# Expert down-projections: the low part of a weight tile written in two VectorE operations of 1024 columns instead of four of 512

## The chip, the cores and the metric

The kernel runs on one core of one Trainium2 chip. The metric is the device time in microseconds (us) of one launch; the times below are of whole launches, and the profile is of one more launch.

## The reference, cut to what matters

Two transformer blocks run one after the other on 256 tokens of width 2048. Each ends in a layer of 16384 experts. A token chooses 128 of them (8 heads, 16 each), and the outputs of the chosen ones are weighted and summed:

```python
u = u_emb[expert]
a = jax.nn.gelu(jnp.einsum('thkd,td->thk', u, xb).astype(jnp.float32), approximate=False)
coef = (g * a).astype(xb.dtype)
return jnp.einsum('thk,thkd->td', coef, v_emb[expert])
```

All tables and results are float32, and the second line of products (`v_emb`, the down-projection) is the part that this case is about.

## The kernel before

The kernel does the expert layers densely. The up-projection (stages `u1`, `u2`) multiplies all tokens with all 16384 rows of the table `u`. The down-projection (stages `v1`, `v2`, one for each block) multiplies a matrix of coefficients, mostly zeros, with the table `v`. A stage works through 128 weight tiles. Tile i of `v` is 128 rows (one for each partition) of 2048 columns, cut into four quarters c = 0 to 3 of 512 columns.

TensorE multiplies in the format fp32r, which keeps fewer bits than float32, so that each number is split into a high and a low part, and a product is made of three: high by high, high by low, low by high. The path of a weight tile is this:

- SyncE starts two DMAs of 512 KB into a half each of `raw` (`load_down`, line 1745). `raw` has four halves, room for two tiles. A half is free again once both of its quarters have been subtracted: SyncE waits for `lo_ready` (line 1748).
- ScalarE casts a quarter of `raw` into `w_hi` (`split`, line 2141), once the half has landed and once TensorE has used that same quarter of the tile before (`quarter_used`, line 2140), since `w_hi` and `w_lo` have room for one tile only. It counts `hi_ready` up by one.
- VectorE subtracts: `w_lo` = `raw` - `w_hi` for that quarter (`low`, lines 2463 to 2468). It waits for `hi_ready` of this quarter and counts `lo_ready` up by one.
- TensorE waits for `lo_ready` of this quarter and then multiplies (`out_tile`, lines 524 to 536). Quarters 0 and 1 take six matmuls of 512 columns each (lines 533 to 535 for both halves of the tokens), quarters 2 and 3 take three each, 18 in a tile. The last of a quarter counts `quarter_used` up.

For the half of the tokens that quarters 2 and 3 leave out, the few rows that are wanted are gathered by GpSimd (line 2422) and multiplied in 32 groups of 16 small matmuls a stage (`quad`, line 545), each after one tile, nearly every fourth (`QUADS_AFTER`).

The order on VectorE in a tile is the function `lows` (line 833): the low part of the coefficients (line 835, after ScalarE's line 659), the transpose of one activation tile for two tiles later (line 831), and then the four subtractions. In stage `v1`, VectorE also does steps of two generators that prepare tables for the second block (`dve_s5_tables`, `dve_s5_inputs`), one step ahead of a tile's `lows`. Each engine runs its instructions in the order in which they are written; the waits are on semaphores.

Of the kernel before, what the change touches and what calls it, by code (L numbers as in the profile page):

```python
# [8 lines left out]
F32 = mybir.dt.float32  # L9
# [3 lines left out]
ALU = mybir.AluOpType  # L13
# [96 lines left out]
def build_two_blocks(nc, a):  # L110
# [3 lines left out]
    with ExitStack() as ctx:  # L114
        def sb(name, shape, dt=F32):
            return ctx.enter_context(nc.sbuf_tensor("sb_" + name, shape, dt))

        def sem(name):
            return ctx.enter_context(nc.semaphore(name))
# [5 lines left out]
        w_hi = sb("w_hi", [P, 4, 512], F32R)  # L125
        w_lo = sb("w_lo", [P, 4, 512], F32R)
        raw = sb("raw", [P, 4, 1024])
# [178 lines left out]
        hi_ready, lo_ready = sem("hi_ready"), sem("lo_ready")  # L306
# [395 lines left out]
        def dve_experts(dve, blk, link, root_of, low, stage):  # L702
# [120 lines left out]
            b = base[f"v{blk}"]  # L823

            def turn_tile(i, k):

                slot, n = (k // 4) % 2, k % 4
                if n == 0:
                    dve.wait_ge(acts_loaded[slot], (i - k) * 2 + (256 * (blk - 1) + 16))
                blocks = acts_blocks[slot].rearrange("p (g m) -> p g m", g=8)[:, :, 32 * n:32 * n + 32]  # L830
                dve.transpose(turned_acts[:, k % 2, :].rearrange("p (g x) -> p g x", g=8), blocks).then_inc(acts_turned, 1)  # L831

            def lows(i, k, turn=True):
                dve.wait_ge(c_hi, i + (128 * (blk - 1) + 1))
                dve.tensor_tensor(act_hl[:, k % 2, T:2 * T], gate_e[:, i, :], act_hl[:, k % 2, 0:T].bitcast(F32), ALU.subtract).then_inc(c_lo, 1)
                if turn:
                    turn_tile(i + 2, (k + 2) % 8)
                low(i + b, (b + k) % 2)

            def make_indices():  # L840

# [34 lines left out]
            def step(i):  # L876
                lows(i, i % 8, i < 126)
                next(indices, None)
                for q in QUADS_AFTER[i]:
                    place(q)  # L880
# [2033 lines left out]
```

## Time and profile before

| | us |
|---|---|
| median of 3 launches | 4000.11 |
| lowest, highest | 3993.66, 4000.45 |
| the profiled launch, its own time | 3994.13 |
| span of the profiled launch | 3992.0 |
| stage `v1`, in the profile | 1421.7 to 2085 |
| stage `v2`, in the profile | 3340 to 3970 |

The profile gives each engine's busy time: PE is TensorE's matmuls, PEld its weight loads (which overlap them), DVE is VectorE, ACT is ScalarE, POOL is GpSimd, SP is SyncE. A matmul's record is longer than the distance to the next, since they are pipelined, so distances are read from the starts. Times of rows are counted from the span's start. A name such as `sb_w_lo<-sb_raw,sb_w_hi` is what is written and what is read.

### The profile page before, as it was taken

The numbers are of one execution on the slowest core, as the hardware profiler recorded it, in microseconds if no ns is written. First come the engines' busy times: TensorE is split into PE (matmuls) and PEld (weight loads), VectorE is DVE, ScalarE is ACT, GpSimd is POOL, SyncE is SP. The second block draws the span as 40 slices with busy tenths as digits, with TensorE's granted clock in tenths as the row PEclk, the third lists the DMA queues.
The fourth block names the chain that finished last, engine by engine and source line by source line (L and its number), as shares of the span: only waits on it lengthen the run. The fifth ranks groups of instructions, "written<-read, shape, count | busy, mean of one in ns | idle before, by whom it ended". The sixth has DMA issues, their size and how long they took to land.

```text
span 3992.0 us, 67297 instructions
## 1 busy us (share of the span) xinstructions
PE 3874.7 (97%) x20852; PEld 3208.0 (80%) x20852; DVE 3224.7 (81%) x5720; ACT 2190.8 (55%) x3915; POOL 1116.6 (28%) x1021
## 2 busy tenths in 40 slices
PE   8999999999999999998999999999999999999998
PEld 8978899888888876666679899988888887677676
DVE  6467677986999977988889987788789997777777
ACT  5445544555666655555564465455556665555555
POOL 4100010000122256766640001100012223666663
PEclk9999999999999999999999999999999999999999
DMA  6534656776666689999985545667766668999996
GB/s 224 180 109 144 200 176 189 215 215 216 202 199 199 199 311 346 358 369 339 358 296 203 184 153 159 203 187 216 217 203 201 199 196 280 348 369 363 345 363 248
DMA packets 335907, 966.52 MB, mean 242 GB/s; under 512 B 38256, under 2 KB 105584, under 8 KB 332400
## 3 DMA queue, kind: packets, MB, share of 16 engines
q1 hardware_dynamic: 285728, 812.75, 61.2%
q0 software_dynamic: 45056, 134.38, 9.1%
q10 hardware_dynamic: 4944, 17.06, 1.1%
q8 instruction: 105, 1.72, 0.2%
q14 instruction: 74, 0.61, 0.0%
HBM read 913.72 MB, written 50.33 MB: 241 GB/s over the span
## 4 chain that ended last, share of the span: by engine, by line
PE 77%; DVE 10%; DMA 9%; ACT 2%; issue 1%; SPq 0%; ACTq 0%; DVEq 0%
PE psum L474 12%; PE psum L476 12%; PE psum L475 12%; DMA sb_raw<-in_v 9%; DVE sb_w_lo L2467 6%; PE psum L533 5%; PE psum L1860 5%; PE psum L1862 5%; PE psum L1861 5%; PE psum L534 4%; PE psum L535 4%; PE psum L2052 2%; PE psum L2054 2%; PE psum L2053 2%; PE psum L545 2%; ACT sb_w_hi L2141 2%
## 5 line engine op out<-in xcount | busy, mean ns | idle before, releaser
L2141 ACT CAST sb_w_hi<-sb_raw 128x512 fp32r<-128x512 f32 x2736 | 1671.6, 621 | 1522.2 <-PE psum L476 482.5
L2467 DVE TENSOR_TENSOR sb_w_lo<-sb_raw,sb_w_hi 128x512 fp32r<-128x512 f32 x2736 | 1880.2, 724 | 694.0 <-ACT sb_w_hi L2141 686.2
L474 PE MATMUL psum<-sb_w_hi,sb_act_hl 128*128 128x512 f32 x2048 | 799.5, 390 | 0.3
L476 PE MATMUL psum<-sb_w_lo,sb_act_hl 128*128 128x512 f32 x2048 | 798.4, 390 | 0.0
L475 PE MATMUL psum<-sb_w_hi,sb_act_hl 128*128 128x512 f32 x2048 | 797.7, 390 | 0.0
L533 PE MATMUL psum<-sb_w_hi,sb_act_hl 128*128 128x512 f32 x1536 | 620.3, 404 | 72.1 <-DVE sb_w_lo L2467 70.9
L534 PE MATMUL psum<-sb_w_lo,sb_act_hl 128*128 128x512 f32 x1536 | 605.5, 394 | 0.0
L535 PE MATMUL psum<-sb_w_hi,sb_act_hl 128*128 128x512 f32 x1536 | 604.6, 394 | 0.0
L2398 POOL TENSOR_TENSOR sb_work<-sb_scratch,sb_work 128x512 f32 x128 | 173.7, 1357 | 1389.1 <-ACT sb_scratch L609 1389.1
L533 PEld LDWEIGHTS psum<-sb_w_hi,sb_act_hl 128*128 128x128 f32 x1536 | 291.6, 190 | 218.5 <-issue 153.9
L1860 PE MATMUL psum<-sb_act_hl,sb_w_hi 128*128 128x256 f32 x1488 | 428.5, 288 | 27.3 <-DVE sb_w_lo L2467 13.8
L474 PEld LDWEIGHTS psum<-sb_w_hi,sb_act_hl 128*128 128x128 f32 x2048 | 384.5, 188 | 81.5 <-DVE sb_w_lo L2467 6.2
L476 PEld LDWEIGHTS psum<-sb_w_lo,sb_act_hl 128*128 128x128 f32 x2048 | 384.5, 188 | 80.5
L475 PEld LDWEIGHTS psum<-sb_w_hi,sb_act_hl 128*128 128x128 f32 x2048 | 384.7, 188 | 74.3
L1861 PE MATMUL psum<-sb_act_hl,sb_w_hi 128*128 128x256 f32 x1488 | 422.3, 284 | 0.0
L1862 PE MATMUL psum<-sb_act_hl,sb_w_lo 128*128 128x256 f32 x1488 | 422.1, 284 | 0.0
L2407 POOL TENSOR_TENSOR sb_work<-sb_scratch,sb_work 128x256 f32<-128x256 f32 x256 | 260.4, 1018 | 338.1 <-DVE sb_scratch L831 336.6
L535 PEld LDWEIGHTS psum<-sb_w_hi,sb_act_hl 128*128 128x128 f32 x1536 | 292.2, 190 | 64.1
L534 PEld LDWEIGHTS psum<-sb_w_lo,sb_act_hl 128*128 128x128 f32 x1536 | 292.6, 190 | 56.2
L1860 PEld LDWEIGHTS psum<-sb_act_hl,sb_w_hi 128*128 128x128 f32 x1488 | 286.8, 193 | 33.2 <-issue 17.3
L2429 POOL DMA_INDIRECT sb_scratch<-acts_mid,sb_slots x256 | 279.4, 1091 | 69.1 <-issue 62.0
L1861 PEld LDWEIGHTS psum<-sb_act_hl,sb_w_hi 128*128 128x128 f32 x1488 | 286.9, 193 | 0.5
(402 smaller groups left out, 4992.1 us busy)
## 6 DMA issues: line engine op xcount, KB each, us to landing
sb_raw<-in_u SPq DMA_DIRECT2D x512, 512.0 KB, 3.6
sb_raw<-in_v SPq DMA_DIRECT2D x512, 512.0 KB, 6.4
sb_raw<-in_w_z SPq DMA_DIRECT2D x82, 512.0 KB, 4.3
sb_raw<-in_w_gates SPq DMA_DIRECT2D x64, 512.0 KB, 3.6
acts_mid<-sb_up_acts SPq DMA_DIRECT2D x124, 256.0 KB, 5.2
sb_raw<-in_w_proj SPq DMA_DIRECT2D x56, 512.0 KB, 4.2
sb_raw<-in_w_q SPq DMA_DIRECT2D x48, 512.0 KB, 3.6
sb_raw<-in_w_branch SPq DMA_DIRECT2D x32, 512.0 KB, 4.3
```

Source lines behind the costliest of these rows:

```text
L474: pe.matmul(ps, h, w_hi[:, c, :], start=k == 0, stop=False)
L475: pe.matmul(ps, l, w_hi[:, c, :], start=False, stop=False)
L476: return pe.matmul(ps, h, w_lo[:, c, :], start=False, stop=k == 15)
L533: pe.matmul(ps, c_h, w_hi[:, c, :], start=first, stop=False, skip_group_check=True)
L534: pe.matmul(ps, c_h, w_lo[:, c, :], start=False, stop=False, skip_group_check=True)
L535: mm = pe.matmul(ps, c_l, w_hi[:, c, :], start=False, stop=False, skip_group_check=True)
L1860: pe.matmul(ps, w_h, hi[:, k, :], start=start and kk == 0, stop=False)
L1861: pe.matmul(ps, w_h, lo[:, k, :], start=False, stop=False)
L1862: mm = pe.matmul(ps, w_l, hi[:, k, :], start=False, stop=stop and kk == 3)
L2141: act.copy(w_hi[:, c, :], raw[:, 2 * par + c // 2, (c % 2) * 512:(c % 2) * 512 + 512]).then_inc(hi_ready, 1)
L2429: pool.indirect_dma_start(picked_acts[:, at:at + 1], None, acts_flat, bass.IndirectOffsetOnAxis(ap=act_index[:, at:at + 1], axis=0)).then_ ...
L2467: dve.tensor_tensor(w_lo[:, c, :], raw[:, 2 * par + c // 2, (c % 2) * 512:(c % 2) * 512 + 512], w_hi[:, c, :].bitcast(F32), ALU.subtract). ...
```

## The change

In the down-projections, `lows` no longer calls `low` for its tile. It does the subtraction in two operations, one for each half of `raw`. Each waits until both of its quarters are cast, covers 1024 columns, and counts `lo_ready` up by two at its end. This holds for all 128 tiles of both stages: 256 tiles, 512 operations of 1024 columns in the place of 1024 of 512. ScalarE, TensorE, SyncE and GpSimd keep their instructions and waits. The function `low` stays as it is for all other stages.

```diff
                 if turn:
                     turn_tile(i + 2, (k + 2) % 8)
-                low(i + b, (b + k) % 2)
+                for h in range(2):
+                    dve.wait_ge(hi_ready, (i + b) * 4 + (2 * h + 2))
+                    dve.tensor_tensor(w_lo[:, 2 * h:2 * h + 2, :].rearrange("p c n -> p (c n)"), raw[:, 2 * ((b + k) % 2) + h, :],
+                                      w_hi[:, 2 * h:2 * h + 2, :].rearrange("p c n -> p (c n)").bitcast(F32), ALU.subtract).then_inc(lo_ready, 2)
```

On VectorE, two tiles of stage `v1` follow each other like this in the kernel before:

```order
L835 TENSOR_TENSOR sb_act_hl<-sb_work,sb_act_hl 128x256 [waits c_hi,dve_step]
L831 STREAM_TRANSPOSE sb_scratch<-sb_up_acts 128x256
L2467 TENSOR_TENSOR sb_w_lo<-sb_raw,sb_w_hi 128x512 [waits hi_ready] x4
L835 TENSOR_TENSOR sb_act_hl<-sb_work,sb_act_hl 128x256 [waits c_hi]
L831 STREAM_TRANSPOSE sb_scratch<-sb_up_acts 128x256
L2467 TENSOR_TENSOR sb_w_lo<-sb_raw,sb_w_hi 128x512 [waits hi_ready] x4
```

And at the same place in the changed kernel:

```order
L835 TENSOR_TENSOR sb_act_hl<-sb_work,sb_act_hl 128x256 [waits c_hi,dve_step]
L831 STREAM_TRANSPOSE sb_scratch<-sb_up_acts 128x256
L840 TENSOR_TENSOR sb_w_lo<-sb_raw,sb_w_hi 128x1024 [waits hi_ready] x2
L835 TENSOR_TENSOR sb_act_hl<-sb_work,sb_act_hl 128x256 [waits c_hi]
L831 STREAM_TRANSPOSE sb_scratch<-sb_up_acts 128x256
L840 TENSOR_TENSOR sb_w_lo<-sb_raw,sb_w_hi 128x1024 [waits hi_ready] x2
```

Nothing has moved past anything; four rows have become two, and the line of these is 840.

## Rows read from the trace of the kernel before

**Rows 1.** The page: an engine's busy time, share of the span, instructions.

```profile
PE 3874.7 (97%) x20852; PEld 3208.0 (80%) x20852; DVE 3224.7 (81%) x5720; ACT 2190.8 (55%) x3915; POOL 1116.6 (28%) x1021
```

**Rows 2.** Windows: length; PE, PEld, DVE, ACT, POOL busy; clock; DMA share; GB/s.

```profile
1421.00:2085.00 664.00, 618.04 (x2837) 448.89 (x2837) 546.10 (x1004) 374.23 (x686) 426.92 (x382) 0.98 0.95 347
3340.00:3970.00 630.00, 603.57 (x2823) 444.51 (x2822) 466.11 (x845) 346.87 (x645) 406.71 (x382) 0.99 0.94 347
1985.00:2010.00 25.00, 22.41 (x103) 15.99 (x102) 24.90 (x39) 14.46 (x29) 17.51 (x15) 1.00 0.85 305
3656.00:3664.00 8.00, 6.82 (x23) 5.09 (x23) 4.93 (x11) 4.29 (x9) 2.79 (x3) 0.80 1.01 381
```

**Rows 3.** Groups in 1421 to 2087: count, busy, mean; idle before, its releasers.

```profile
L2467 DVE TENSOR_TENSOR sb_w_lo<-sb_raw,sb_w_hi 128x512 fp32r<-128x512 f32 x515 | 386.2, 790 | 107.6 <-ACT sb_w_hi L2141 106.4
L533 PE MATMUL psum<-sb_w_hi,sb_act_hl 128*128 128x512 f32 x768 | 312.7, 407 | 45.7 <-DVE sb_w_lo L2467 45.0
L2141 ACT CAST sb_w_hi<-sb_raw 128x512 fp32r<-128x512 f32 x514 | 308.7, 620 | 286.2 <-DMA sb_raw<-in_v 159.5 <-PE psum L535 118.4
```

**Rows 4.** The same groups in 3344 to 3970.

```profile
L2467 DVE TENSOR_TENSOR sb_w_lo<-sb_raw,sb_w_hi 128x512 fp32r<-128x512 f32 x508 | 362.7, 748 | 157.4 <-ACT sb_w_hi L2141 156.4
L533 PE MATMUL psum<-sb_w_hi,sb_act_hl 128*128 128x512 f32 x763 | 305.7, 401 | 26.4 <-DVE sb_w_lo L2467 25.9
L2141 ACT CAST sb_w_hi<-sb_raw 128x512 fp32r<-128x512 f32 x507 | 303.2, 621 | 274.9 <-DMA sb_raw<-in_v 153.0 <-PE psum L535 113.2
```

**Rows 5.** Timeline of PE, a tile that waits for nothing: start, length, instruction.

```profile
3723.99 0.39 PE L533 MATMUL psum<-sb_w_hi,sb_act_hl 128*128 128x512 f32 x1
...
3725.12 0.39 PE L535 MATMUL psum<-sb_w_hi,sb_act_hl 128*128 128x512 f32 x1
...
3726.48 0.39 PE L535 MATMUL psum<-sb_w_hi,sb_act_hl 128*128 128x512 f32 x1
...
3728.07 0.39 PE L533 MATMUL psum<-sb_w_hi,sb_act_hl 128*128 128x512 f32 x1
```

**Rows 6.** Timeline of ACT beside it, casts of the next tile's quarters.

```profile
3725.55 0.62 ACT L2141 CAST sb_w_hi<-sb_raw 128x512 fp32r<-128x512 f32 x1 [0.43 <-PE psum L535]
3726.91 1.98 ACT L2141 CAST sb_w_hi<-sb_raw 128x512 fp32r<-128x512 f32 x3 [0.74 <-PE psum L535]
```

**Rows 7.** Timeline of a tile whose half of `raw` landed late.

```profile
3599.95 0.69 DVE L2467 TENSOR_TENSOR sb_w_lo<-sb_raw,sb_w_hi 128x512 fp32r<-128x512 f32 x1
...
3601.89 2.23 ACT L2141 CAST sb_w_hi<-sb_raw 128x512 fp32r<-128x512 f32 x4 [1.66 <-DMA sb_raw<-in_v]
...
3602.54 2.52 DVE L2467 TENSOR_TENSOR sb_w_lo<-sb_raw,sb_w_hi 128x512 fp32r<-128x512 f32 x4 [1.20 <-ACT sb_w_hi L2141]
...
3603.40 0.47 PE L533 MATMUL psum<-sb_w_hi,sb_act_hl 128*128 128x512 f32 x1
...
3603.71 0.40 PE L534 MATMUL psum<-sb_w_lo,sb_act_hl 128*128 128x512 f32 x1
```

**Rows 8.** The line of a 1024-wide subtraction of the same types: ns min/median/max.

```profile
L1670 DVE TENSOR_TENSOR sb_ys_lo<-sb_work,sb_ys_hi x2: 1217/1218/1219, 2362.4 to 2399.0; 128x1024 fp32r<-128x1024 f32 x2
```

**Rows 9.** Timeline of PE around a group of small matmuls.

```profile
3607.38 0.39 PE L535 MATMUL psum<-sb_w_hi,sb_act_hl 128*128 128x512 f32 x1
...
3609.55 0.50 PE L533 MATMUL psum<-sb_w_hi,sb_act_hl 128*128 128x512 f32 x1
```

**Rows 10.** Timeline of PE: the starts of two tiles that follow each other.

```profile
1991.14 0.47 PE L533 MATMUL psum<-sb_w_hi,sb_act_hl 128*128 128x512 f32 x1 [0.56 <-DVE sb_w_lo L2467]
...
1996.42 0.47 PE L533 MATMUL psum<-sb_w_hi,sb_act_hl 128*128 128x512 f32 x1 [0.94 <-DVE sb_w_lo L2467]
```

**Rows 11.** DMA of `v`: all issues, then those in 1985 to 2010; us to landing.

```profile
sb_raw<-in_v SPq DMA_DIRECT2D x512, 512.0 KB, 6.4
...
sb_raw<-in_v SPq DMA_DIRECT2D x9, 512.0 KB, 3.6
```

**Rows 12.** Timeline of PE: the start of a tile after a long wait.

```profile
3654.71 0.47 PE L533 MATMUL psum<-sb_w_hi,sb_act_hl 128*128 128x512 f32 x1 [2.84 <-DVE sb_w_lo L2467]
```

## The prediction

> **What bounds the kernel now.** I read the page first, for who is busy. TensorE is at 97% and VectorE at 81% of the span [rows 1]. Only the two down-projection stages are touched, so the windows come next [rows 2]. Stage v1 takes 664 us and v2 630 us, 1294 of the 3992 us. In both, TensorE is busy 93 to 96% and the DMA engines 94 to 95%, while they move 347 GB/s. Two things are near their limit there, and the groups say which of them makes TensorE wait [rows 3, 4]: its matmuls waited for the subtraction 45.0 us in v1 and 25.9 us in v2, and ahead of that ScalarE's casts waited for a half of raw 159.5 and 153.0 us.
>
> Then the anatomy of a tile that waits for nothing. It begins at 3723.99 and the next at 3728.07 [rows 5], so a tile costs **4.08 us**, which is 18 distances of 0.227. A group of small matmuls puts 3607.38 to 3609.55, 2.17 us, in the place of 0.23 [rows 9], so 1.94 more after 32 of the 128 tiles. If TensorE never waited, a stage would take 128 x 4.08 + 32 x 1.94 = 522 + 62 = 584 us. What v1 has above that is 80 us and v2 46 us, 126 in all: the late halves, VectorE's own delays, and some slow clock.
>
> **The change, part by part.** It removes four subtractions of 512 columns a tile and adds two of 1024. There are two effects of opposite sign.
>
> (a) VectorE's own work. A subtraction of 1024 columns with the same types takes 1.218 us [rows 8]. One of 512 takes 0.69, and four back to back took 2.52 us [rows 7], so their starts were (2.52 - 0.69) / 3 = 0.61 apart and two take 1.30. Two operations of 1024 in the place of four save 0.16 us a tile on VectorE, which is busy 546 and 466 us of the stages [rows 2] and so is free for 118 and 164 us. That is worth nothing where TensorE doesn't wait for VectorE's queue. It could help in the tiles of v1 in which tables are prepared (first rival).
>
> (b) The wait. The first operation of a tile now covers quarters 0 and 1. TensorE wants quarter 0 first, but the operation can't begin until quarter 1 has been cast, and that can't be until TensorE has used quarter 1 of the tile before, because w_hi holds one tile. In the free tile, the last matmul on quarter 1 starts at 3726.48 and the next tile at 3728.07 [rows 5], so that **1.59 us** are there. The path that has to fit in is:
>
> - last matmul's start to the cast's start, 3726.48 to 3726.91 [rows 5, 6]: 0.43
> - the cast's start to the subtraction's start, 3601.89 to 3602.54 [rows 7]: 0.65
> - the subtraction's start to TensorE's first matmul, 3602.54 to 3603.40 for one of 512 [rows 7]: 0.86. For one of 1024 this grows by 1.22 - 0.69 = 0.53 [rows 7, 8]: 1.39
>
> The sum is **2.47 us**, which is 0.88 more than there is. After a pause the first distance on TensorE is 0.31 and not 0.23 (3603.40 to 3603.71, rows 7), so a tile costs 0.96 more: 5.04 us. Before the change the same path hung on quarter 0, whose last matmul starts at 3725.12 [rows 5]: 2.95 us were there and 0.43 + 0.65 + 0.86 = 1.94 wanted, so it was hidden with a microsecond to spare. Nothing hides it now, except in the 32 tiles that follow a group of small matmuls: these give 1.94 us more, and the 0.88 is covered.
>
> The second operation costs nothing. Count from the old tile's start, 3723.99. The cast of quarter 1 starts at 2.92 [rows 6] and the first operation at 3.57, and it ends at 4.79. TensorE uses quarter 3 six matmuls, 1.36 us, after quarter 1, so its cast starts at 4.28 and the second operation at 4.93; it ends at 6.15. TensorE begins the new tile at 2.49 + 2.47 = 4.96 and asks for quarter 2 twelve matmuls later, at 7.7. Queued on VectorE behind the second operation are lines 835 and 831 and then the next first operation, which can't start before 3.57 + 5.04 = 8.61, so 2.46 us are there. In the old tile of 4.08 us these two lines stood beside four subtractions spaced 0.61, so they take at most 4.08 - 2.44 = 1.64. At least 0.8 us are left for the table steps of v1.
>
> VectorE's operations are often disturbed: the mean of 512 columns is 0.790 and 0.748 us in the stages and not 0.69 [rows 3, 4]. Over the operations that is 51 and 29 us, or 0.20 and 0.12 us for each of 256 pairs. What was hidden before lies now on the path in 96 tiles a stage: 19 + 11 = 30 us. Its bounds are 0, if the disturbances fall on second operations, and twice that.
>
> **The sum.** A stage would take at least 96 x 5.04 + 32 x 6.02 = 484 + 193 = 677 us, and with disturbances 696 (v1) and 688 (v2). Against 664 and 630 that is +32 and +58, together **+90 us**, if all of the 126 us of old excess vanish. Do they? A slower tile gives the DMA engines more time: the same bytes (630 x 347 GB/s = 219 MB) over 688 us are 318 GB/s. The trace has a stretch that runs at such a pace, 1985 to 2010, with tiles 5.28 us apart [rows 10]: 305 GB/s, DMA share 0.85 [rows 2], and a median of 3.6 us to landing in place of 6.4 [rows 11]. So most late halves come in time. But a half is also freed later than before, 0.65 + 1.22 after the cast of its second quarter starts instead of 0.65 + 0.69, and where one is late it costs more: the two casts take 1.2 us (four took 2.23), and TensorE starts 1.39 after that, 2.6 in the place of the 1.51 us of rows 7. I let a third of the excess stay, 42 us, between bounds of none and all. That gives +132 us. The profiled launch took 3994.13, so 4126; the median of the launches is 6 us above it, 0.15%, which is also about what a measurement can tell (0.2% is 8 us). I forecast **4130 us**.
>
> **Clock.** The mean granted clock is 0.98 and 0.99 in the stages [rows 2]. It fell to half, 1.2 GHz, after long pauses: after a wait of 2.84 us [rows 12] the window 3656 to 3664 has 0.80. In the stretch 1985 to 2010 TensorE paused in every tile, 0.56 and 0.94 us in rows 10, and the clock stayed at 1.00 [rows 2]. The new pauses are like these, so I put nothing down for it. The range covers a few slow spells.
>
> **The rivals.**
>
> *VectorE paces the stages, and the change is faster.* In the table steps of v1 the subtractions stand behind other work: the tile of rows 10 lasted 5.28 us and the next still waited 0.94 for the subtraction. The new tile of 5.04 would be no slower there. If this were so in most tiles, all of TensorE's 45.0 + 25.9 us on the subtraction [rows 3, 4] could go: 4000 - 71 = 3929. The Trainium skill (VectorE: DVE Perf Modes, section on the TRN2 errata) speaks for this side: the memory's latency is paid once for each instruction, so fewer and larger ones are better. By its cost of 58 cycles plus one for each column, at 0.96 GHz, an estimate is 0.06 us saved a pair, 31 us of VectorE's time over both stages. By that rule the trace agrees: rows 7 and 8 give 1.30 - 1.22 = 0.08. It decides only if the first operation were ready within 1.59 us of quarter 1's last matmul; the path above needs 2.47. Chance 0.03.
>
> *The DMA engines set the pace and hide the pause; no change.* For it speaks their share of 0.95. Against it: stretches move up to 381 GB/s [rows 2], at which 219 MB take 575 us, well under 688. Time 4000. Chance 0.03.
>
> *The excess stays whole.* If late halves come as late as before, each on top of the pause, it is 4000 + 90 + 126 = 4216. The slower freeing of raw speaks for it, rows 11 against. Chance 0.12.
>
> *The excess and the disturbances vanish.* 2 x 677 = 1354, +60: 4060. It is the lower end of my own forecast.
>
> **How the numbers follow.** My forecast, 4060 to 4200, has a chance of 0.82, the whole excess 0.12, and the other two 0.03 each. I take 4060 to 4200 as the range, which leaves out less than 2 in 10. Faster 0.03, same 0.03, slower 0.94.
>
> **What would show it.** In the changed kernel, matmuls of line 533 wait for line 840 some 190 times, 0.6 to 1 us each. The first operation of a tile starts right after the cast of quarter 1 and takes 1.22 us or more. Free tiles are 5.0 us apart, and 4.08 appears no more. ScalarE's waits for raw fall to half or less, and the DMA share of v2 to about 0.87. A line 840 near 0.7 us, tiles still 4.08 apart, or waits of line 533 on something other than line 840 would make the prediction wrong; so would a granted clock well under 0.98 in the stages, which would push the time above the range.

## The result, and the profile after

| | before | after |
|---|---|---|
| median of 4 launches, us | 3996.89 | 4105.69 |
| lowest, highest | 3990.69, 4000.45 | 4103.3, 4109.53 |
| the profiled launch, its own time | 3994.13 | 4103.3 |
| span of the profiled launch | 3992.0 | 4101.5 |

The ratio is **1.0275**, 95% interval 1.0257 to 1.0293: 109 us slower, where 4130 was forecast, within 4060 to 4200. The profiled launches are 109.2 us apart.

The page of the changed kernel, busy time of the engines; [rows 1] answer to it:

```profile
PE 3888.9 (95%) x20852; PEld 3191.7 (78%) x20852; DVE 3123.7 (76%) x5208; ACT 2211.4 (54%) x3915; POOL 1126.9 (27%) x1021
```

VectorE has 512 instructions fewer and works 101 us less, and the kernel is 109 us longer: its own work was not what the stages waited for. The windows of both stages, from the first matmul to the last, columns as in [rows 2]:

```profile
1422.00:2124.00 702.00, 616.31 (x2822) 437.65 (x2822) 488.07 (x746) 381.55 (x682) 435.11 (x382) 1.00 0.91 327
3382.00:4079.00 697.00, 615.89 (x2816) 437.07 (x2817) 419.27 (x589) 355.62 (x642) 409.81 (x382) 1.00 0.88 313
```

By the starts of the first and the last matmul, stage v1 lasted 660.8 us before and 700.5 after, and v2 628.8 and 696.6. That is 39.7 + 67.8 = 107.5 us, all but 2 of the difference. The DMA share fell from 0.95 and 0.94 to 0.91 and 0.88, and the granted clock rose to 1.00.

What the two groups wait for, in v1 and then in v2; [rows 3, 4] answer to them:

```profile
L840 DVE TENSOR_TENSOR sb_w_lo<-sb_raw,sb_w_hi 128x1024 fp32r<-128x1024 f32 x256 | 323.8, 1272 | 207.0 <-ACT sb_w_hi L2144 195.1
L2144 ACT CAST sb_w_hi<-sb_raw 128x512 fp32r<-128x512 f32 x513 | 316.9, 621 | 315.7 <-PE psum L535 253.0 <-DMA sb_raw<-in_v 49.3
L533 PE MATMUL psum<-sb_w_hi,sb_act_hl 128*128 128x512 f32 x768 | 311.6, 406 | 85.7 <-DVE sb_w_lo L840 84.9 <-ACT sb_last_acts L600 0.8
```

```profile
L840 DVE TENSOR_TENSOR sb_w_lo<-sb_raw,sb_w_hi 128x1024 fp32r<-128x1024 f32 x256 | 316.0, 1236 | 273.7 <-ACT sb_w_hi L2144 259.7
L2144 ACT CAST sb_w_hi<-sb_raw 128x512 fp32r<-128x512 f32 x509 | 314.6, 621 | 337.1 <-PE psum L535 277.9 <-DMA sb_raw<-in_v 45.8
L533 PE MATMUL psum<-sb_w_hi,sb_act_hl 128*128 128x512 f32 x768 | 311.4, 406 | 81.6 <-DVE sb_w_lo L840 80.8 <-ACT sb_last_acts L600 0.8
```

Read the last group of each: TensorE waited for the subtraction 84.9 and 80.8 us, against 45.0 and 25.9. The middle one shows what ScalarE waited for. The late halves (DMA) fell from 159.5 and 153.0 us to 49.3 and 45.8, and TensorE's releases took their place, 253.0 and 277.9 us. So TensorE waits for VectorE, VectorE for ScalarE, and ScalarE for TensorE: a ring.

A turn of it, from the timelines of TensorE, ScalarE and VectorE in stage v2:

```profile
3758.19 0.39 PE L535 MATMUL psum<-sb_w_hi,sb_act_hl 128*128 128x512 f32 x1
...
3759.55 0.39 PE L535 MATMUL psum<-sb_w_hi,sb_act_hl 128*128 128x512 f32 x1
3760.72 0.47 PE L533 MATMUL psum<-sb_w_hi,sb_act_hl 128*128 128x512 f32 x1 [0.78 <-DVE sb_w_lo L840]
```

```profile
3758.62 1.98 ACT L2144 CAST sb_w_hi<-sb_raw 128x512 fp32r<-128x512 f32 x3 [0.75 <-PE psum L535]
```

```profile
3759.34 2.58 DVE L840 TENSOR_TENSOR sb_w_lo<-sb_raw,sb_w_hi 128x1024 fp32r<-128x1024 f32 x2 [1.87 <-ACT sb_w_hi L2144]
```

The last matmul on quarter 1 starts at 3758.19, its cast at 3758.62, the subtraction at 3759.34, and the next tile at 3760.72: 0.43 + 0.72 + 1.38 = 2.53 us. TensorE's work in between had been issued by 3759.55, 1.17 us earlier, where the next matmul would have come 0.23 later. Of the 127 distances between tiles in v2, 87 lie between 5.10 and 5.19 us, and 32 near 6.11, behind a group of small matmuls. None is below 5.09.

### The profile page after: what moved, and what is told of

It reads as the page before. It is cut to its first block, busy times and chain, and to the rows that moved or that the text cites. A ratio compares the mean times of both kernels' runs of the same rounds, so it can differ in the third digit from the quotient of the medians.

```text
span 4101.5 us, 67297 instructions
## 1 busy us (share of the span) xinstructions
PE 3888.9 (95%) x20852; PEld 3191.7 (78%) x20852; DVE 3123.7 (76%) x5208; ACT 2211.4 (54%) x3915; POOL 1126.9 (27%) x1021
## 4 chain that ended last, share of the span: by engine, by line
PE 82%; DVE 10%; ACT 4%; issue 2%; DMA 1%; DVEq 0%; ACTq 0%; SPq 0%
PE psum L474 11%; PE psum L476 11%; PE psum L475 11%; PE psum L533 7%; PE psum L535 6%; PE psum L534 6%; DVE sb_w_lo L840 6%; PE psum L1863 5%; PE psum L1865 5%; PE psum L1864 5%; ACT sb_w_hi L2144 3%; PE psum L545 3%; PE psum L2055 2%; PE psum L2057 2%; PE psum L2056 2%
## 5 line engine op out<-in xcount | busy, mean ns | idle before, releaser
L2144 ACT CAST sb_w_hi<-sb_raw 128x512 fp32r<-128x512 f32 x2736 | 1690.6, 622 | 1613.4 <-PE psum L535 530.9
L2470 DVE TENSOR_TENSOR sb_w_lo<-sb_raw,sb_w_hi 128x512 fp32r<-128x512 f32 x1712 | 1132.3, 699 | 429.3 <-ACT sb_w_hi L2144 423.6
L840 DVE TENSOR_TENSOR sb_w_lo<-sb_raw,sb_w_hi 128x1024 fp32r<-128x1024 f32 x512 | 639.8, 1254 | 480.7 <-ACT sb_w_hi L2144 454.8
L2410 POOL TENSOR_TENSOR sb_work<-sb_scratch,sb_work 128x256 f32<-128x256 f32 x256 | 234.1, 915 | 431.0 <-DVE sb_scratch L831 430.2
L2432 POOL DMA_INDIRECT sb_scratch<-acts_mid,sb_slots x256 | 326.1, 1274 | 67.8 <-issue 59.9
L1863 PEld LDWEIGHTS psum<-sb_act_hl,sb_w_hi 128*128 128x128 f32 x1488 | 286.7, 193 | 33.3 <-issue 17.7
```

Of the source, the lines that this page charges most:

```text
L840: dve.tensor_tensor(w_lo[:, 2 * h:2 * h + 2, :].rearrange("p c n -> p (c n)"), raw[:, 2 * ((b + k) % 2) + h, :], w_hi[:, 2 * h:2 * h + 2, ...
L1863: pe.matmul(ps, w_h, hi[:, k, :], start=start and kk == 0, stop=False)
L2144: act.copy(w_hi[:, c, :], raw[:, 2 * par + c // 2, (c % 2) * 512:(c % 2) * 512 + 512]).then_inc(hi_ready, 1)
L2470: dve.tensor_tensor(w_lo[:, c, :], raw[:, 2 * par + c // 2, (c % 2) * 512:(c % 2) * 512 + 512], w_hi[:, c, :].bitcast(F32), ALU.subtract). ...
```

## Which of the two operations costs

The expectations of the runs weigh named theories. W is the prediction's: the round trip of quarter 1 through cast and subtraction no longer fits beside TensorE's work. L: the length of the operation costs, not the wait. R: the halves of `raw` are freed later, and the DMA engines fall behind. V: what the kernel before lost above its matmuls is VectorE's own queue.

Two kernels do one half of the change each. In the first, the subtractions of quarters 0 and 1 are one operation:

```diff
-                low(i + b, (b + k) % 2)
+                for h in range(1):
+                    dve.wait_ge(hi_ready, (i + b) * 4 + (2 * h + 2))
+                    dve.tensor_tensor(w_lo[:, 2 * h:2 * h + 2, :].rearrange("p c n -> p (c n)"), raw[:, 2 * ((b + k) % 2) + h, :],
+                                      w_hi[:, 2 * h:2 * h + 2, :].rearrange("p c n -> p (c n)").bitcast(F32), ALU.subtract).then_inc(lo_ready, 2)
+                low(i + b, (b + k) % 2, (2, 3))
```

> Only quarters 0 and 1 are subtracted in one operation of 1024 columns; quarters 2 and 3 keep two of 512. Theory W: all of the loss sits in the first operation: 4106 us, within 10. Rival R (later freeing of raw, the same for both halves): about half of the loss, 4050. Rival L: also about half, 4050.

Measured: 4107.8 us, ratio 1.0283 (1.0265 to 1.0302). The whole loss is in this operation, as theory W has it, and not half of it, as L and R had it. In the second, quarters 2 and 3 are the pair:

```diff
-                low(i + b, (b + k) % 2)
+                low(i + b, (b + k) % 2, (0, 1))
+                for h in range(1, 2):
+                    dve.wait_ge(hi_ready, (i + b) * 4 + (2 * h + 2))
+                    dve.tensor_tensor(w_lo[:, 2 * h:2 * h + 2, :].rearrange("p c n -> p (c n)"), raw[:, 2 * ((b + k) % 2) + h, :],
+                                      w_hi[:, 2 * h:2 * h + 2, :].rearrange("p c n -> p (c n)").bitcast(F32), ALU.subtract).then_inc(lo_ready, 2)
```

> Only quarters 2 and 3 are subtracted in one operation of 1024 columns; quarters 0 and 1 keep two of 512. Theory W: the second operation has 1.5 us to spare, so 3997 us within 8, or some microseconds less, since VectorE saves 0.08 us a tile. Rivals R and L: about half of the loss, 4050.

Measured: 4009.2 us, ratio 1.0039 (1.0024 to 1.0054). Theory W is right that this isn't half of the loss, and wrong that it is nothing: it is 14 us. What TensorE waited for, in this kernel's list of waits (line 841 is the pair, line 2471 the subtractions of quarters 0 and 1); columns are us in total, times, the longest:

```profile
PE psum L533 <- DVE sb_w_lo L2471: 60.6, 67, 3.9
PEld psum L533 <- DVE sb_w_lo L841: 40.5, 53, 2.9
...
PE psum L533 <- DVE sb_w_lo L841: 20.0, 34, 2.5
```

The weight loads now waited 40.5 us for the pair, in the middle of a tile; in the kernel before they waited 3.5 us for subtractions in all. Without the pause at the tile's start, TensorE asks for quarter 2 at its old pace of 4.08 us a tile. My working of the spare time was for tiles of 5.04 us, and the expectation took it over to a kernel in which they aren't. What stands behind these waits can be read from the same trace. Line 841 never started out of VectorE's queue there: each time it had waited for a cast. In 73 of the 87 waits for it, 54 of the 60.5 us, the cast of quarter 2 or 3 had itself waited for half 1 of `raw`. So the half landed late, and two casts and the longer operation stood behind it. ScalarE's waits for late halves are 331.8 us in this kernel and 312.6 in the one before; how much of the 14 us is that, and how much the longer operation, no run takes apart.

## Wait or length

This kernel has the wait of the change without its longer operations:

```diff
-                low(i + b, (b + k) % 2)
+                for c in range(4):
+                    dve.wait_ge(hi_ready, (i + b) * 4 + (c // 2 * 2 + 2))
+                    dve.tensor_tensor(w_lo[:, c, :], raw[:, 2 * ((b + k) % 2) + c // 2, (c % 2) * 512:(c % 2) * 512 + 512],
+                                      w_hi[:, c, :].bitcast(F32), ALU.subtract).then_inc(lo_ready, 1)
```

> The four subtractions of 512 columns stay, but the one on quarter 0 waits until quarter 1 is cast (and that on quarter 2 until quarter 3 is), so that the wait of the change is there without its longer operation. Theory W (the round trip of quarter 1 through cast and subtraction no longer fits beside TensorE's work): in the changed kernel the trip takes 0.43 + 0.72 + 1.38 = 2.53 us; with 512 columns it is 0.53 shorter, 2.00, against the 1.59 that are there. So a pause of 0.41 and 0.12 for the restart, tiles of 4.6 us, stages of 96 x 4.6 + 195 = 637 us and some 25 us of late halves each: 3997 + 35 = 4032 us, between 4010 and 4060. Rival L (the length of the operation is what costs, not the wait): 3997, within 8. Rival R (halves of raw are freed later, and the DMA engines fall behind): here a half is freed about when it was, so 3997 too.

Measured: 4054.4 us, ratio 1.0155 (1.0134 to 1.0175), inside theory W's bounds but 22 us above its middle. The pace is what was forecast. Two tile starts, in v2:

```profile
3712.20 0.47 PE L533 MATMUL psum<-sb_w_hi,sb_act_hl 128*128 128x512 f32 x1 [0.17 <-DVE sb_w_lo L840]
...
3716.73 0.47 PE L533 MATMUL psum<-sb_w_hi,sb_act_hl 128*128 128x512 f32 x1 [0.17 <-DVE sb_w_lo L840]
```

They are 4.53 us apart, and the middle of all distances in v2 is 4.59. Late halves are the rest: ScalarE still waited 118.0 us for them in v2, where the expectation allowed TensorE to lose 25 a stage to them. So the wait alone costs 59 us, and the 0.53 us of longer operation the other 50. Both are on the ring, and theory L, which put the wait at nothing, is out.

The other way, one operation for the whole tile:

```diff
-                low(i + b, (b + k) % 2)
+                at = 2 * ((b + k) % 2)
+                dve.wait_ge(hi_ready, (i + b) * 4 + 4)
+                dve.tensor_tensor(w_lo.rearrange("p c n -> p (c n)"), raw[:, at:at + 2, :].rearrange("p h n -> p (h n)"),
+                                  w_hi.rearrange("p c n -> p (c n)").bitcast(F32), ALU.subtract).then_inc(lo_ready, 4)
```

> One operation of 2048 columns for the whole tile. Theory W: it waits for the cast of quarter 3, whose last matmul starts only 0.23 us before the next tile. The trip is 0.43 + 0.72 + 1.38 + 2 x 0.53 = 3.59 us, so a pause of 3.36 and 0.12 for the restart, in every tile also behind the groups of small matmuls: 7.56 us a tile, 968 a stage, 1936 for both in the place of 1290: 4640 us. If the pauses make the granted clock fall, as they did after waits of 2.8 us, TensorE's 4.08 us become up to 8.2 and the time lies above that, up to 5700. Rivals R and L give no more than the sum of their parts: VectorE saves time and a half is freed up to 1.6 us later; under 4300.

Measured: 4912 us in two launches (4901 and 4923), ratio 1.2296 (1.2261 to 1.2331). First the timeline of TensorE, then of VectorE, then the window of stage v2:

```profile
4335.30 0.47 PE L533 MATMUL psum<-sb_w_hi,sb_act_hl 128*128 128x512 f32 x1 [1.34 <-DVE sb_w_lo L840]
...
4339.24 0.39 PE L535 MATMUL psum<-sb_w_hi,sb_act_hl 128*128 128x512 f32 x1
4342.82 0.47 PE L533 MATMUL psum<-sb_w_hi,sb_act_hl 128*128 128x512 f32 x1 [3.20 <-DVE sb_w_lo L840]
```

```profile
4340.38 2.29 DVE L840 TENSOR_TENSOR sb_w_lo<-sb_raw,sb_w_hi 128x2048 fp32r<-128x2048 f32 x1 [4.54 <-ACT sb_w_hi L2144]
```

```profile
3792.00:4899.00 1107.00, 760.02 (x2817) 540.59 (x2818) 393.12 (x459) 355.71 (x639) 373.52 (x382) 0.85 0.57 197
```

A tile at full clock takes 7.52 us, against 7.56 worked out. The rest above 4640 is the clock: with a pause of 3.35 us in such a tile (3.58 between the last two starts shown, less the usual 0.23), the granted clock of the stage is 0.85, so it stands for a part of the time at 1.2 GHz, and the middle distance of the tiles is 9.14 us.

## What the late halves hide

The kernel before lost 126 us to other things than matmuls, and the forecast needed to know how much of that would go. Two tries to take the late halves away. The first left out half of the partitions:

```diff
-                        sp.dma_start(raw[:, slot, :], v[i, h]).then_inc(raw_loaded[slot], 16)
+                        sp.dma_start(raw[0:64, slot, :], v[i, h][0:64]).then_inc(raw_loaded[slot], 16)
```

> The kernel before, but each DMA of v brings 64 of the 128 partitions (half of the bytes; the other half of each tile is stale data, so the output isn't the layer's). It takes the late halves away. Theory W holds that the kernel before lost 126 us of its two stages above the 584 us of pure matmuls, mostly to late halves: 3997 - 100 = 3897 us, between 3880 and 3925, the rest being VectorE's table steps in v1. Rival V (the excess is VectorE's own queue and its disturbances): 3960 or more.

> The changed kernel with the same half of the bytes of v left out. Theory W: its stages take 701 and 697 us, of which 687 are tiles of 5.12 us and groups of small matmuls, so there are only 23 us to gain: 4106 - 20 = 4086 us, between 4080 and 4098, and the change costs some 190 us over the light kernel before instead of 109. Rival R (later freed halves make the DMA engines the bound): the loss goes away with the bytes, and the time falls by 60 us or more.

Measured: 4053.8 us for the kernel before with it and 4134.4 for the changed one, ratios to the kernel before 1.0155 (1.0131 to 1.0179) and 1.0353 (1.0323 to 1.0383). Both are slower than with all the bytes, so the edit didn't do what it was for. The windows of the first kernel's stages:

```profile
1423.00:2096.00 673.00, 617.08 (x2814) 445.23 (x2813) 543.56 (x1000) 366.48 (x679) 424.09 (x382) 0.98 0.93 243
3354.00:4022.00 668.00, 612.69 (x2821) 443.49 (x2821) 460.45 (x844) 342.55 (x644) 414.68 (x382) 0.99 0.92 228
```

The DMA engines are as busy as before, at 243 and 228 GB/s in the place of 347. Both expectations missed, by 157 and 48 us, and these two say nothing on theories V and R. The second try keeps the 128 partitions and cuts the columns:

```diff
-                        sp.dma_start(raw[:, slot, :], v[i, h]).then_inc(raw_loaded[slot], 16)
+                        sp.dma_start(raw[:, slot, 0:128], v[i, h][:, 0:128]).then_inc(raw_loaded[slot], 16)
```

> The kernel before, but each DMA of v brings only the first 128 of 1024 columns of a half, on all 128 partitions (64 KB in the place of 512 KB; the rest of each tile is stale data, so the output isn't the layer's). Half of the partitions left out had left the DMA engines as busy as before (share 0.94 at 234 GB/s) and the halves as late, so that it had taken nothing away; this takes the load away. Theory W: the kernel before lost most of its 126 us above pure matmuls to late halves, 3997 - 90 = 3907 us, between 3880 and 3930. Rival V (VectorE's own queue): 3960 or more.

> The changed kernel with the same 64 KB DMAs of v (the output isn't the layer's). Theory W: only the 23 us above its tiles of 5.12 us can go, 4106 - 20 = 4086 us, between 4080 and 4100; the change then costs about 180 us over the same kernel without it. Rival R (later freed halves): the cost of the change shrinks to under 60 us once nothing is late.

Measured: 3918.2 us for the kernel before with it (ratio 0.9808, 0.9794 to 0.9822), and 4095.3 us for the changed one (1.0252, 1.0237 to 1.0266). Both stages of each, first the kernel before with small loads, then the changed one:

```profile
1422.00:2038.00 616.00, 599.35 (x2818) 440.30 (x2818) 548.53 (x1001) 381.55 (x681) 435.69 (x382) 1.00 0.60 185
3297.00:3893.00 596.00, 592.19 (x2818) 444.10 (x2817) 455.54 (x844) 358.73 (x643) 432.52 (x382) 1.00 0.57 172
```

```profile
1423.00:2120.00 697.00, 616.14 (x2819) 437.38 (x2820) 485.54 (x746) 383.19 (x680) 432.08 (x382) 1.00 0.53 163
3380.00:4073.00 693.00, 616.47 (x2821) 437.46 (x2822) 418.24 (x588) 357.61 (x642) 403.44 (x382) 1.00 0.49 148
```

ScalarE's waits for late halves fell from 312.6 to 9.8 us in the first of them. The kernel before gets within 12 us of its 584 in v2, and within 32 in v1, where the table steps are. So some 77 us of its excess were late halves and what they brought with them: the clock stood at 1.2 GHz for 34 us of its two stages, and for 3 without them, which alone is worth up to 15. The changed kernel gets 10 us back from the same. Without late halves, the change costs 177 us, and rival R, which had under 60, is out, as is V, which had 3960 or more for the kernel before. 2 x 96 pauses of 0.94 us are 180, and with 0.12 us of restart behind each 203, so some of it is hidden here too, beside the 44 us that the kernel before still has above its 1168. In the full kernels 67 of the 177 stood in time that the kernel before spent on late halves. That is why 109 us were measured, and why v1, with more excess, lost only 39.7 us and v2 67.8.

## A try at something faster

Table steps stand ahead of the first subtraction of a tile on VectorE, and so does the transpose of line 831. Two kernels move the transpose behind the subtractions of quarters 0 and 1, one with single subtractions and one with the pair of quarters 2 and 3. The edit of the first:

```diff
+                low(i + b, (b + k) % 2, (0, 1))
                 if turn:
                     turn_tile(i + 2, (k + 2) % 8)
-                low(i + b, (b + k) % 2)
+                low(i + b, (b + k) % 2, (2, 3))
```

> The kernel before with the transpose of line 831 moved on VectorE: after the subtractions of quarters 0 and 1 instead of ahead of them. If the subtraction of quarter 0 waits in VectorE's queue behind it, as at 1995.63 in the kernel before, tiles with table steps begin 0.36 us earlier: 10 to 15 us less in v1, 3985 us. If late halves are all that matters: 3997 within 5.

> Quarters 2 and 3 in one operation of 1024, and the transpose of line 831 between quarter 1 and that operation. The kernel with the one operation for quarters 2 and 3 alone was 14 us slower than before. If that is since it ends 0.53 us later than the subtraction of quarter 3 did and pushes back lines 835, 831 and the next quarter 0 on VectorE (quarter 0 started over 0.3 us late in half of the tiles of v1), moving the transpose out of that queue gives 8 us or more back: 3990 to 4001 us. If it is since half 1 of raw is freed later, it stays at 4009.

Measured: 4020.1 us (1.0058, 1.0043 to 1.0073) and 4023.0 us (1.0068, 1.0052 to 1.0084). Neither branch of either expectation: both are slower, by 25 and 28 us. Waits of TensorE in the first of them:

```profile
PE psum L533 <- DVE sb_w_lo L2468: 93.7, 96, 4.0
...
PEld psum L533 <- DVE sb_act_hl L835: 34.1, 31, 2.5
PEld psum L533 <- DVE sb_w_lo L2468: 15.6, 19, 1.7
```

TensorE now waited 34.1 us for the low part of the coefficients (line 835), against 2.5 in the kernel before. My reading is that the transpose had filled time ahead of the subtractions; behind quarter 1 it pushes back quarters 2 and 3 and, with them, line 835 of the next tile. GpSimd's step on the turned tile moves along with it, and the subtractions of over 0.79 us, all of which run beside that step (see the disturbances, below), rose from 139 to 175. No run takes the two apart. The second kernel can't say whether the 14 us come from VectorE's queue or from a late half, since its edit had a cost of its own; the trace of the kernel with the second pair speaks for the half. No version that still does the whole layer beats the kernel before.

## The prediction, step by step: the time and the mechanism held, three terms were off

**The ring (b), right in kind, a little small.** The path was worked out as 2.47 us and takes 2.53. The term that was off is the cast's start to the subtraction's start, 0.65, which is 0.72 in the changed kernel: the timelines above show it, 3758.62 to 3759.34. The restart was put at 0.08 and costs 0.12, since not the first distance alone is longer: from the tile's start at 3755.58 the last matmul of quarter 1 comes 2.61 us later, where a tile without a pause has 2.49. So a tile takes 2.61 + 2.53 = 5.14 us and not 5.04, a tile with small matmuls 6.11 and not 6.02, and the floor of a stage is 96 x 5.14 + 32 x 6.11 = 689 us, not 677. (The expectations above have 5.12 and 687.) TensorE waited for line 840 at 192 starts; some 190 were named.

**The second operation costs nothing.** True beside the first: with the first pair alone the time is that of the full change (4107.8 and 4105.7). At the old pace it costs 14 us.

**The disturbances, 30 us, missed.** The mean of line 840 is 1.272 and 1.236 us, its undisturbed length 1.226, so over all 512 operations there are 12 + 3 us to distribute, and not 51 + 29. The step that failed is that I took them as an even share of every operation. They belong to one instruction of GpSimd, the multiplication that takes the tile that VectorE's transpose (line 831) has turned, and starts right behind it (line 2407, in the changed kernel 2410). The kernel before, then the changed one; its line 840 at 3759.34 stands above:

```profile
3611.51 0.87 POOL L2407 TENSOR_TENSOR sb_work<-sb_scratch,sb_work 128x256 f32<-128x256 f32 x1 [3.28 <-DVE sb_scratch L831]
3611.91 1.01 DVE L2467 TENSOR_TENSOR sb_w_lo<-sb_raw,sb_w_hi 128x512 fp32r<-128x512 f32 x1 [0.48 <-ACT sb_w_hi L2141]
```

```profile
3757.56 0.86 POOL L2410 TENSOR_TENSOR sb_work<-sb_scratch,sb_work 128x256 f32<-128x256 f32 x1 [1.30 <-DVE sb_scratch L831]
```

In both stages before, 275 subtractions of `low` ran beside line 2407, and 139 of them took over 0.79 us; of the 747 others none took over 0.76. In the changed kernel the ring holds back the first subtraction until 1.5 (v1) and 1.9 us (v2) after the transpose, at the median, when GpSimd's 0.9 us are mostly over. Only 70 of line 840 ran beside it, and 32 of these took over 1.33 us, none of the others. So the pause itself took the disturbances away. GpSimd's multiplications became shorter as well, 0.915 us on the mean in place of 1.019. No run leaves line 2407 out, so this rests on the two traces alone.

**The excess, 42 us, too large.** With the disturbances, 1397 - 2 x 689 = 19 us are left above the floor. I had argued with a median landing of 3.6 us in a slow stretch; in the changed kernel it is 5.7, hardly below 6.4. ScalarE's waits for late halves fell to a third all the same, 312.6 to 95.1 us. The median was the wrong row to argue from; the waits are the right one.

**The sum.** Floor 60 + disturbances 30 + excess 42 = 132 was forecast. Measured: a floor of 2 x 689, 88 us above the 1290 of before (the prediction had 1294), and 19 on it: 107. A term too small by 28 and two too large by 53 together, so that they leave the sum 25 us too large.

**The rivals.** That VectorE paces the stages fell: it works 47 us less in v2, and v2 loses most. VectorE's busy time fell 101 us, and TensorE gained nothing from it. The Trainium skill (VectorE: DVE Perf Modes, section on the TRN2 errata) says that larger operations pay the fixed cost less often. The trace agrees for VectorE's own time, with the 0.08 us a pair of rows 7 and 8, 41 us over 512 pairs; the larger part of the 101 us, some 65, is the disturbances that went. That the DMA engines hide the pause holds in part, for 67 of 177 us. That the excess stays whole is refuted by the fall of its waits to a third.

**The clock.** Nothing was put down for it, and it gained a little: the changed kernel's trace has 4 spells at 1.2 GHz, the one at its very end included, and the kernel before had 11. Within the two stages they last 7 us in place of 34, which is worth up to 14 us and is part of the excess that went. The window of v2 has 1.00 with pauses of a microsecond in most tiles. Pauses of 3.35 us in the tiles gave 0.85.

## What to carry to other kernels

Two buffers' producer steps can be merged for free only if the ring still closes: take the last use of the later buffer, add the copy, the merged operation and the handovers, and compare that with the consumer's work until it needs the earlier one. Here 2.53 us had to fit into 1.59. If a ring was hidden beside late transfers, part of the loss is hidden too, so cost a change against the stage's floor and its excess one after the other, and read the excess from the waits, not from a median of landing times.

## What the runs showed of the hardware that was not expected

A DMA of half the partitions is no lighter for the DMA engines here: 64 of 128 partitions, 256 KB in the place of 512, left their share at 0.92 to 0.93 while the rate fell from 347 GB/s to 228 and 243, and the median to landing went from 6.4 to 6.9 us. The same queue with 64 KB over all 128 partitions had shares of 0.57 and 0.60.

VectorE's subtractions were clearly longer than undisturbed only where they ran beside one instruction of GpSimd, its multiplication of 128x256 (139 of 275 before, 32 of 70 after). Beside its gathers alone, those of 512 columns kept 0.69 us on the mean, in 600 cases.
